# Transposing the FFN activations by DMA in two 16-bit planes instead of on TensorE

## The diff under test

`hidden_turn` moves to ScalarE's DMA queue. GpSimd copies the low and the high 16-bit words of `T3` into two planes in `T2`; four DMA transposes (plane by token tile, 128 x 512 words of 2 bytes) write them turned into `XL`; GpSimd joins the words back into `T3`. `hidden_high` and `hidden_low` read `T3` instead of PSUM. In a chunk, ScalarE issues the transposes after split 6, and `hidden_high` and `hidden_low` come after split 10 instead of split 8. One semaphore in another layer is merged with a second one.

```diff
+        h_words = T3[:, :].bitcast(U16).rearrange("p (t n w) -> p t n w", t=NT, w=2)
+        plane_tok = T2[:, :].bitcast(U16).rearrange("p (w t n) -> p w t n", w=2, t=NT)
+        plane_chan = flat(XL[:, :, :]).bitcast(U16).rearrange("p (w n s) -> p w n s", w=2, n=4)
+        hT_words = T3[:, :].bitcast(U16).rearrange("p (n s w) -> p n s w", n=4, w=2)
...
+        def hidden_turn(queue):
+            for w in range(2):
+                for t in range(NT):
+                    queue.dma_start_transpose(plane_chan[:, w, :, t * P:(t + 1) * P], plane_tok[:, w, t, :]).then_inc(s_turned, 16)
...
             with act.Fori(1, 11) as j:
                 qj = q + 4 * j
-                splits(qj, 4, 9)
+                splits(qj, 4, 6)
+                act.wait_ge(s_words, 22 * l + 2 * j - 1)
+                split(qj, 6)
+                hidden_turn(act)
+                splits(qj, 7, 11)
                 hidden_high(act, l, j - 1)
-                splits(qj, 9, 12)
+                splits(qj, 11, 12)
                 gate(qj, j)
                 splits(qj, 12, 20)
 
         def hidden_high(act, l, j):
-            act.wait_ge(s_htr, 11 * l + j + 1)
-            act.activation(HT[:, bass.ds(4 * j, 4), 0, :], quad(6), ACT.Copy).then_inc(s_hh, 1)
+            act.wait_ge(s_words, 22 * l + 2 * j + 2)
+            act.activation(HT[:, bass.ds(4 * j, 4), 0, :], f3(T3), ACT.Copy).then_inc(s_hh, 1)
...
+                splits(q3, 4, 7)
+                act.wait_ge(s_words, 22 * l + 21)
+                hidden_turn(act)
+                splits(q3, 7, 11)
+                hidden_high(act, l, 10)
                 load_post_weight(a["g_post_ffn"][l:l + 1])
...
             with dve.Fori(1, 11) as j:
                 qj = q + 4 * j
-                splits(qj, 4, 9)
+                splits(qj, 4, 11)
                 hidden_low(dve, l, j - 1)
-                splits(qj, 9, 20)
+                splits(qj, 11, 20)
...
+            for l in range(DEPTH):
+                for j in range(11):
+                    pool.wait_ge(s_h, 11 * l + j + 1)
+                    for w in range(2):
+                        ins = pool.tensor_copy(plane_tok[:, w, :, :], h_words[:, :, :, w])
+                    ins.then_inc(s_words, 1)
+                    pool.wait_ge(s_turned, 64 * (11 * l + j + 1))
+                    for w in range(2):
+                        ins = pool.tensor_copy(hT_words[:, :, :, w], plane_chan[:, w, :, :])
+                    ins.then_inc(s_words, 1)
...
-        def hidden_turn(pe, l, j):
-
-            pe.wait_ge(s_h, 11 * l + j + 1)
-            h = by_token(T3)
-            for t in range(NT):
-                for n in range(4):
-                    last = pe.transpose(quad(6)[:, n, t * P:(t + 1) * P], h[:, t, n * P:(n + 1) * P], ident)
-            last.then_inc(s_htr, 1)
...
-                chunk_N(q + 4 * j, 0, 4, lambda i: hidden_turn(pe, l, j - 1) if i == 3 else None)
+                chunk_N(q + 4 * j, 0, 4)
```

More of the change, by code:

```diff
@@ L9 @@
 F32R = mybir.dt.float32r
+U16 = mybir.dt.uint16
 ALU = mybir.AluOpType
@@ L296, in build @@
         s_sg, s_pad, s_glu, s_cv = (sem("s_" + n) for n in "sg pad glu cv".split())
-        s_act, s_h, s_htr, s_hh, s_ht = (sem("s_" + n) for n in "act h htr hh ht".split())
+        s_act, s_h, s_hh, s_ht = (sem("s_" + n) for n in "act h hh ht".split())
+        s_words, s_turned = sem("s_words"), sem("s_turned")
         s_gb, s_sf, s_sfs, s_rf, s_rfi, s_pn = (sem("s_" + n) for n in "gb sf sfs rf rfi pn".split())
@@ L320, in build @@
         s_groot, s_wst, s_eg, s_fac2, s_pte, s_on2, s_tap, s_fc = (sem("s2_" + n) for n in "groot wst eg fac2 pte on2 tap fc".split())
-        s_lc, s_scv, s_gvn, s_wue2, s_ks, s_oz = (sem("s2_" + n) for n in "lc scv gvn wue2 ks oz".split())
+        s_lc, s_scv, s_gvn, s_wue2, s_ks = (sem("s2_" + n) for n in "lc scv gvn wue2 ks".split())
         s_zs, s_y2h, s_y2t, s_cj = (sem("s2_" + n) for n in "zs y2h y2t cj".split())
         block = ctx.enter_context(nc.Block())
+        def hidden_turn(queue):
+            for w in range(2):
+                for t in range(NT):
+                    queue.dma_start_transpose(plane_chan[:, w, :, t * P:(t + 1) * P], plane_tok[:, w, t, :]).then_inc(s_turned, 16)
         @block.sync
@@ L551, in mixers_act, with glu_act @@
                     y_high(12 + i, ycT[:, i, :])
-        def glu_act(act, splits, q, l):
+        def glu_act(act, split, splits, q, l):
             def gate(qj, j):
@@ L940, in _ @@
                 norm_in(2 * l + 1, G_FFN, q + (U_IN1 + U_OUT) // 4)
-                glu_act(act, splits, q + (U_IN1 + U_OUT) // 4, l)
-                act.wait_ge(s_h, 11 * l + 11)
+                glu_act(act, split, splits, q + (U_IN1 + U_OUT) // 4, l)
+                q3 = q + (U_IN1 + U_OUT + U_UP) // 4
+                splits(q3, 4, 7)
[3 more added lines that the diff above has]
+                hidden_high(act, l, 10)
                 load_post_weight(a["g_post_ffn"][l:l + 1])
[L945 to L948, removed]
+                wide_phase(q3, 2 * l + 1, FKT, 11, bank=glu_bank,
                            params=second_params if l == DEPTH - 1 else lambda: layer_params(l + 1, 0))
@@ L1109, in hidden_low @@
             dve.wait_ge(s_hh, 11 * l + j + 1)
-            dve.tensor_tensor(HT[:, bass.ds(4 * j, 4), 1, :], quad(6), HT[:, bass.ds(4 * j, 4), 0, :].bitcast(F32),
+            dve.tensor_tensor(HT[:, bass.ds(4 * j, 4), 1, :], f3(T3), HT[:, bass.ds(4 * j, 4), 0, :].bitcast(F32),
                               ALU.subtract).then_inc(s_ht, 1)
@@ L1300, in mixers2_dve @@
                 dve.wait_ge(s_zs, 1)
-                dve.tensor_tensor(o_by, o_by, z.rearrange("p t (h c) -> p (t h) c", c=P), ALU.mult).then_inc(s_oz, 1)
+                dve.tensor_tensor(o_by, o_by, z.rearrange("p t (h c) -> p (t h) c", c=P), ALU.mult).then_inc(s_on, 1)
             if u == SGU_MEAN_AT:
@@ L1611, in _ @@
                 q3 = q + (U_IN1 + U_OUT + U_UP) // 4
-                splits(q3, 4, 9)
+                splits(q3, 4, 11)
                 hidden_low(dve, l, 10)
-                splits(q3, 9, FKT + 4)
+                splits(q3, 11, FKT + 4)
                 post_weighted(True, 2 * l + 1, glu_bank)
@@ L1770, in glu_pe, with down_pe @@
                 pe.wait_ge(s_act, 11 * l + j)
-                chunk_N(q + 4 * j, 0, 4, lambda i: hidden_turn(pe, l, j - 1) if i == 3 else None)
+                chunk_N(q + 4 * j, 0, 4)
                 chunk_N(q + 4 * j + 2, 0, 2)
-        def down_pe(pe, wide_units, wide_tail, q, l, bank=out_bank, turn_at=0, params=None, tail=TAIL):
+        def down_pe(pe, wide_units, wide_tail, q, l, bank=out_bank, params=None, tail=TAIL):
             hidden = lambda i, kt: pe.wait_ge(s_ht, 11 * l + i // 4 + 1)
             order = list(range(FKT))
-            if turn_at:
+            if l < DEPTH:
                 pe.wait_ge(s_act, 11 * l + 11)
-                wide_units(q, 0, HT, order, 0, 0, turn_at, hidden, bank)
-                hidden_turn(pe, l, 10)
-            wide_units(q, 0, HT, order, 0, turn_at, FKT, hidden, bank)
+            wide_units(q, 0, HT, order, 0, 0, FKT, hidden, bank)
             if params:
@@ L1927, in mixers2_pe @@
             if u == GDN_TURN_AT:
-                pe.wait_ge(s_oz, 1)
+                pe.wait_ge(s_on, 2)
                 for m in range(8):
@@ L2169, in _ @@
                 q3 = q1 + (U_OUT + U_UP) // 4
-                down_pe(pe, wide_units, wide_tail, q3, l, glu_bank, 4, lambda: next_params(l))
+                down_pe(pe, wide_units, wide_tail, q3, l, glu_bank, lambda: next_params(l))
             pe.wait_ge(s_const2, 16)
```

## The computation

```python
h = rmsnorm(x, g_pre_ffn[l])
f = (jax.nn.silu(h @ w_gate[l]) * (h @ w_up[l])) @ w_down[l]
x = x + rmsnorm(f, g_post_ffn[l])
```

## Baseline

| what | value |
|---|---|
| time, median of 3 runs | 3312.76 us (3312.13 to 3312.94) |
| span of the profiled execution | 3309.5 us |
| TensorE matmul busy | 3287.6 us (99%) |
| VectorE busy | 2018.1 us (61%) |
| ScalarE busy | 1648.7 us (50%) |
| GpSimd busy | 0.2 us |
| from 400 to 840 us: DMA share, rate | 0.64, 189 GB/s |
| a gate or up weight unit, issue to landing (median) | 3.7 us |

### Profiler output for the unedited kernel

How to read it: one execution, slowest core, us unless ns; L and a number is a source line. 1 busy time by engine, 2 the same in 40 slices (tenths; PEclk the granted TensorE clock), 3 DMA queues, 4 the chain that set the end, 5 groups by cost and what they waited for, 6 DMA issues and landing times. The chain is left out here.

```text
span 3309.5 us, 45850 instructions
## 1 busy us (share of the span) xinstructions
PE 3287.6 (99%) x17071; PEld 2815.2 (85%) x17071; DVE 2018.1 (61%) x2493; ACT 1648.7 (50%) x2039; POOL 0.2 (0%) x4
## 2 busy tenths in 40 slices
PE   8999999999999999999999999999999999999999
PEld 8888888888888988888888888899898888888887
DVE  6876654455444797664545544477665777777544
ACT  5565544444343556554444434465544656556443
POOL 0000000000000000000000000000000000000000
PEclk9999999999999999999999999999999999999999
DMA  7645666666666654566666666655356565665664
GB/s 230 181 130 173 182 188 188 190 190 186 208 192 192 186 176 134 175 180 191 188 187 190 190 203 196 192 152 170 115 153 210 166 196 181 185 197 180 215 192 164
DMA packets 269051, 603.59 MB, mean 182 GB/s; under 512 B 22168, under 2 KB 24701, under 8 KB 268925
## 3 DMA queue, kind: packets, MB, share of 16 engines
q1 hardware_dynamic: 263949, 592.39, 58.8%
q10 hardware_dynamic: 4976, 9.44, 0.9%
HBM read 599.66 MB, written 2.10 MB: 182 GB/s over the span
## 5 line engine op out<-in xcount | busy, mean ns | idle before, releaser
L1400 DVE TENSOR_TENSOR WL<-WS,WH 128x1024 fp32r<-128x1024 f32 x1120 | 1363.5, 1223 | 1112.1 <-ACT WH L791 1111.0
L791 ACT ACTIVATE WH<-WS 128x1024 fp32r<-128x1024 f32 x1120 | 1176.8, 1059 | 1446.7 <-PE PS L1964 1375.2
L1964 PE MATMUL PS<-WH,XT 128*128 128x512 f32 x4544 | 1400.9, 392 | 0.3 <-ACT XT L812 0.3
L1964 PEld LDWEIGHTS PS<-WH,XT 128*128 128x128 f32 x4544 | 852.6, 188 | 176.0 <-issue 0.7
L1964 PE MATMUL PS<-WL,XT 128*128 128x512 f32 x2272 | 855.1, 389 | 0.0
L1964 PE MATMUL PS<-XT,WH 128*128 128x256 f32 (+1 forms) x3208 | 690.4, 333 | 1.7 <-ACT XT L812 1.3
L1964 PEld LDWEIGHTS PS<-XT,WH 128*128 128x128 f32 x3208 | 537.9, 191 | 49.0 <-ACT PR L845 1.5
L1964 PE MATMUL PS<-WH,HT 128*128 128x512 f32 x2112 | 568.4, 389 | 0.0
L1964 PEld LDWEIGHTS PS<-WL,XT 128*128 128x128 f32 x2272 | 426.9, 188 | 86.5
L1964 PEld LDWEIGHTS PS<-WH,HT 128*128 128x128 f32 x2112 | 396.0, 188 | 82.3 <-DVE WL L1400 0.2
L1964 PE MATMUL PS<-XT,WL 128*128 128x256 f32 x2304 | 451.4, 283 | 0.0
(11 more groups left out here) (276 smaller groups left out, 1135.2 us busy)
## 6 DMA issues: line engine op xcount, KB each, us to landing
WS<-in_w_in_dram SPq DMA_DIRECT2D x232, 512.0 KB, 3.7
WS<-in_w_gate_dram SPq DMA_DIRECT2D x176, 512.0 KB, 3.7
WS<-in_w_up_dram SPq DMA_DIRECT2D x176, 512.0 KB, 3.7
WS<-in_w_down_dram SPq DMA_DIRECT2D x176, 512.0 KB, 3.8
WS<-in_ffn_up_dram SPq DMA_DIRECT2D x176, 512.0 KB, 4.4
WS<-in_w_out_dram SPq DMA_DIRECT2D x96, 512.0 KB, 4.2
WS<-in_ffn_down_dram SPq DMA_DIRECT2D x88, 512.0 KB, 4.3
T<-in_g_post_mix_dram ACTq DMA_DIRECT2D x4, 512.0 KB, 5.9
```

The source lines that it names most:

```text
L791: act.activation(WH[:, i % RING, :], WS[:, i % RING, :], ACT.Copy).then_inc(s_hi, 1)
L1400: dve.tensor_tensor(WL[:, i % RING, :], WS[:, i % RING, :], WH[:, i % RING, :].bitcast(F32), ALU.subtract).then_inc(s_lo, 1)
L1964: return pe.matmul(o, w, r, start=start, stop=stop, skip_group_check=True)
```

## Forecast, written ahead of the run

TensorE was taken to bound the gated FFN; 22 chunks at 0.91 us saved give 20 us, 3293 us at best. With small losses from competing weight loads the forecast was 3295 us, range 3290 to 3390.

## On the chip

New time over old: 0.9938, so faster.

The changed kernel takes 3291.26 us (median; 3291.00 to 3291.51), against 3312.45 us for the kernel before in the same comparison. The ratio is 0.9938 with a 95% interval of 0.9926 to 0.9951, that is 21 us or 0.6% faster. The span of the profiled execution fell by about as much, from 3309.5 to 3289.2 us.

The account below looks back on a forecast made before the run.

Parts of the forecast that it names:

- What bounds: Gated FFN: TensorE never idles, ScalarE and VectorE only wait for it; the change takes eight transposes per chunk off TensorE.
- The size: ScalarE's next split waits 2.56 us instead of 1.66; 22 chunks at 0.91 us give 20 us, 3293 us at best.
- competition with the weight loads: DMA transposes competing with weight loads cause small losses: 3295 us expected, against 3293 us at best.
- the lead of the ring: Splits run ahead of TensorE: split 7, at 452.8, feeds a unit that starts near 460.7; the split chain takes 2.6 us.
- Splitting into planes: Activations ready at 445.5, split 6 at 450.0: 4.5 us for two GpSimd copies, each at most twice VectorE's 1.23 us.
- The hold of ScalarE: Issuing transposes from 451.1 may hold ScalarE some 5 us past split 7's slot, at 452.8, without a stall.
- strongest way to a slower kernel: Transposes take 16 us, not 11.6, or hold ScalarE's queue as long: 97 us idle, 3390 us; slower had chance 0.36.
- The landing: For split 11's unit near 471.6, the transposes must land by about 462.7, 11.6 us after the first issue.
- The joins: Two joins after the transposes land, at 2 us each, counted back from split 11's unit starting near 471.6.

## Review

### Why the prediction was right

**What bounds.** The prediction said that TensorE never idles in the gated FFN, so only work taken off it counts. That held. With the eight transposes of each chunk left out of the kernel before, and nothing else changed, the time was 3291.35 us; with the whole change it is 3291.26 us. With the transposes put back into the changed kernel as dead work it was 3311.57 us, the time of before. The main cause of the 21 us is therefore the 176 transposes gone from TensorE; both directions show it.

**The size.** The prediction counted 22 chunks at 0.91 us, read from how late ScalarE's next split came, which gave 20 us. Leaving the transposes out brought 3311.38 - 3291.35 = 20.0 us. Reading the delay of the neighbour was better than the record of the transposes themselves, which overlaps with its neighbours (1.03 us for eight, 22.7 us in all). The 2 us that it added for competition with the weight loads did not come, so 3295 us was 4 us high; the rest of the 4 us is about what the medians of the kernel before differ by from one comparison to the next (3311.38 to 3312.76 us). Weight units did land later (4.4 us instead of 3.7 for the gate), but that stayed inside the lead of the ring.

**Splitting into planes.** The prediction gave GpSimd 4.5 us to split a chunk's activations into planes, at up to 2.5 us a copy. Two copies took 3.0 us and nobody waited for them.

**The hold of ScalarE.** The prediction let the issue of the transposes hold ScalarE some 5 us past the slot of its next split. Four issues hold ScalarE's queue for 5.2 us, 1.3 us each, and the split came 2.6 us late: inside. One step was off, on the safe side: the issue was to begin behind split 6, and it begins with it (448.71 us beside 448.70), about 1.1 us earlier. With every DMA transpose issued twice the split came 8.2 us late and TensorE idled 2.5 us in that chunk, so the limit lies at about 8.2 - 2.5 = 5.7 us.

The prediction's strongest way to a slower kernel, a hold or a landing that overruns the ring's lead, was thus real. It was named with 3390 us for four transposes that land only after 16 us or hold the queue as long; with eight that held it for 10.8 us the kernel took 3390.27 us. That the two numbers agree is chance: the forecast counted idle time alone (4.4 us a chunk), the run had 2.6 us of it and 1.9 us more, mostly from matmuls at half pace after the gap. The 4.4 us fit the late landing alone (16 - 11.6). A hold of 16 us from 451.1 ends 14.3 us past the slot of the split at 452.8, and by the prediction's own limit of some 5 us TensorE would then idle about 9 us a chunk; no run held the queue that long.

**The landing.** The prediction let the last transpose land 11.6 us after the first issue, at 462.7 us on the clock of the trace before. The measurement is 9.5 us (448.7 to 458.3). The chunk runs 1.3 us earlier after the change (split 6 at 448.70 instead of 450.03), so the join, which began when the last one landed, began at 459.6 us on the clock of before. About 3 us were left. The joins took 3.4 us against 4 allowed. This margin depends on where ScalarE waits: with its copy of the joined words (`hidden_high`) and VectorE's (`hidden_low`) two splits earlier the kernel took 3301.89 us and half of the gain was lost.

The Trainium skill (VectorE: DVE Perf Modes, section on the three transpose paths) lists 1309 ns for a DMA transpose of 128 x 128 words of two bytes. A chunk has 16 such blocks, and an estimate from that page alone, one after another, would be 20.9 us, too long to hide. The measurement decides otherwise: all 16 had landed 9.5 us after the first issue (448.7 to 458.3).

### What to carry to other kernels

When one engine bounds a stage, work taken off it is worth its full delay, and a far longer detour (here some 17 us from the activations to the joined words, for 0.9 us) is free as long as each engine on it returns before the ring's lead is used up. So count the lead of each in-order queue at the place where it will be held, and put the wait for the result as late as its use allows. Once the lead is overrun, the bound engine pays for the gap, and it can pay again for a lower clock behind it: behind gaps of 2.1 to 3.1 us (every transpose issued twice) it did in 21 of 22 cases, behind gaps of at most 1.0 us (the two copies two splits earlier) it did not.

### What the runs showed of the hardware

- Issuing a DMA transpose of 128 x 512 words of 2 bytes kept ScalarE's queue for 1.30 us (1.21 to 1.36 over 88 of them), and eight kept it twice as long as four. The same queue delivered the last of four 4.4 us after its issues were over.
- After 2.5 us of idle time TensorE's granted clock was 0.58 on average over the next 4 us, with matmuls at 0.43 us, the pace of the 1.2 GHz level, and then full again (every transpose issued twice). With it a gap of 2.6 us on average cost 4.5 us.
- A VectorE subtraction with two operands in SBUF took 2.01 us instead of 1.23 beside GpSimd's 16-bit copies. The Trainium skill (SBUF — State Buffer, section on SBUF's two separate sides) says that VectorE, with two SBUF inputs, and GpSimd lock a shared port pair for a whole instruction. The trace agrees: the two copies into planes are not alike, the first takes 1.04 us and the second 2.04 us in every chunk. The split began 0.11 us into the first copy and ended 1.08 us behind it (446.36 us), the second copy ended 0.90 us behind the split; each looks as if it did its work only when the one ahead of it was done. GpSimd's copies by their shortest, median and longest ns:

```profile
L1690 POOL COPY T<-T x44: 1037/1538/2039, 400.8 to 1899.1; 128x1024 uint16<-128x1024 uint16 x44
```

- The transposes are 0.52 MB of a chunk's traffic, but their packets took 37% of the DMA engines' time in the 12 us around them (448 to 460 us), where 2.21 MB of weights took 66%.
